# Load slots, threshold updates, index weights, planner costs and the last tile's search in an eight-core encoder layer

**Profiler page.** How to read it: one execution, slowest core, us unless ns; L and a number is a source line. 1 busy time by engine, 2 the same in 40 slices (tenths; PEclk the granted TensorE clock), 3 DMA queues, 4 the chain that set the end, 5 groups by cost and what they waited for, 6 DMA issues and landing times.

```text
span 1300.0 us, 27715 instructions; the slowest of 8 cores (1293.0 to 1300.0 us)
## 1 busy us (share of the span) xinstructions
PE 992.8 (76%) x7908; PEld 534.3 (41%) x7908; DVE 910.8 (70%) x2196; ACT 963.1 (74%) x1704; POOL 326.9 (25%) x766
## 2 busy tenths in 40 slices
PE   2667600999989877896897888889888888777785
PEld 2423200777755434453444443434344434333332
DVE  5377877334346777877888888888888888786531
ACT  2455666655546576796996989898989998996873
POOL 4584020545311233222222222221221111110100
PEclk9756655999989888998998999999999999998998
DMA  8685000977411201101101010101010101000000
GB/s 250 199 258 144 9 0 5 269 206 193 127 62 46 79 10 57 47 15 54 58 2 57 2 58 14 44 23 36 1 57 4 55 2 57 2 17 2 17 1 17
DMA packets 62867, 83.09 MB, mean 64 GB/s; under 512 B 19328, under 2 KB 39552, under 8 KB 62720
## 3 DMA queue, kind: packets, MB, share of 16 engines
q1 hardware_dynamic: 62720, 81.33, 20.8%
HBM read 68.15 MB, written 13.09 MB: 62 GB/s over the span
## 4 chain that ended last, share of the span: by engine, by line
PE 52%; ACT 16%; issue 14%; DVE 10%; DMA 4%; POOL 2%; SPq 1%; DVEq 0%; ACTq 0%; POOLq 0%
PE psx L864 8%; ACT sb_mb L1760 6%; ACT sb_P L1768 5%; PE psx L957 4%; PE psx L1060 4%; PE psx L1062 4%; PE psx L1109 4%; PE psx L1116 3%; PE psx L1050 3%; PE psx L978 3%; PE psx L1051 3%; DVE sb_sc L1414 2%; PE psx L1087 2%; ACT sb_rr L1746 2%; DVE sb_mb L1478 1%
## 5 line engine op out<-in xcount | busy, mean ns | idle before, releaser
L1768 ACT ACTIVATE sb_P<-psx 128x512 bf16<-128x512 f32 x676 | 418.3, 625 | 116.6 <-PE psx L1036 56.6
L1478 DVE TENSOR_SCALAR_CACHE_REDUCE sb_mb<-sb_sc,sb_bis 128x1664 bf16<-128x1664 f32 (+13 forms) x159 | 243.5, 1532 | 77.6 <-POOL sb_bis L1896 75.3
L1746 ACT ACTIVATE sb_rr<-psx,sb_wabs 128x512 f32<-128x512 f32 (+4 forms) x376 | 252.5, 679 | 37.4 <-DVE sb_sc L1414 16.8
L1414 DVE SCALAR_TENSOR_TENSOR sb_sc<-sb_rr,sb_wsgn,sb_sc 128x512 f32<-128x512 f32 (+4 forms) x329 | 229.7, 698 | 28.9 <-ACT sb_rr L1746 14.7
L1760 ACT ACTIVATE sb_mb<-sb_sc,sb_bis 128x2464 bf16<-128x2464 f32 (+14 forms) x145 | 212.7, 1467 | 37.4 <-DVE sb_bis L1497 34.7
L864 PE MATMUL psx<-sb_w_in_b,sb_hT 128*128 128x512 bf16 (+2 forms) x800 | 187.4, 382 | 16.8 <-DVE sb_sga L1316 3.6
L1109 PE MATMUL psx<-sb_KA_ckv,sb_P 128*128 128x129 bf16 x1088 | 106.1, 222 | 43.7 <-ACT sb_P L1768 40.4
L978 PE MATMUL psx<-sb_KT,sb_qiT 128*128 128x512 bf16 (+3 forms) x304 | 109.7, 363 | 20.0 <-ACT sb_rr L1746 14.8
L1109 PEld LDWEIGHTS psx<-sb_KA_ckv,sb_P 128*128 128x128 bf16 x1088 | 74.3, 98 | 117.0 <-issue 96.1
L864 PEld LDWEIGHTS psx<-sb_w_in_b,sb_hT 128*128 128x128 bf16 x800 | 78.4, 103 | 102.2 <-issue 40.1
L1060 PE MATMUL psx<-sb_qbT,sb_KT 128*128 128x512 bf16 x272 | 108.4, 399 | 9.5 <-DVE sb_mb L1507 5.4
(11 more groups left out here) (236 smaller groups left out, 1862.0 us busy)
## 6 DMA issues: line engine op xcount, KB each, us to landing
sb_xb<-xp SPq DMA_DIRECT2D x32, 512.0 KB, 4.1
y_p<-sb_xb SPq DMA_DIRECT2D x16, 512.0 KB, 2.6
sb_cf<-c_ckv SPq DMA_DIRECT2D x24, 256.0 KB, 3.7
sb_cf<-c_k SPq DMA_DIRECT2D x24, 256.0 KB, 4.2
sb_cf<-c_v SPq DMA_DIRECT2D x24, 256.0 KB, 4.6
sb_cf<-c_kidx SPq DMA_DIRECT2D x18, 128.0 KB, 7.5
sb_cf<-w_out SPq DMA_DIRECT2D x4, 512.0 KB, 7.0
sb_xb<-w_out SPq DMA_DIRECT2D x4, 512.0 KB, 7.7
```

Of the source, the lines that this page charges most:

```text
L1414: e.scalar_tensor_tensor(out=dst, in0=rr[no % NRR][:, 0:n], scalar=wsgn[:, h:h + 1], in1=dst, op0=ALU.mult, op1=ALU.add).then_inc(sig("dve ...
L1478: e.tensor_scalar(out=t["mb"][:, 0:nd], in0=t["sc"][:, 0:nd], scalar1=bis[:, 0:1], scalar2=None, op0=ALU.is_ge, op1=ALU.add, accum_out=bis ...
L1746: e.activation(out=rr[no % NRR][:, 0:n], in_=w_bank("dot", key)[:, 0:n], func=AF.Relu, scale=wabs[:, h:h + 1]).then_inc(sig("act_idx", "rr ...
L1768: e.activation(out=Pt[no % 3][0:f["nk"], :], in_=bank(no % 2)[0:f["nk"], :], func=AF.Exp).then_inc(sig("act_att", "P", no), 1)
```

**Starting point.**

| | before |
|---|---|
| time, median of 3 | 1303.47 us |
| profiled execution, its time | 1301.56 us |
| profiled execution, span of the slowest core (3) | 1300.0 us |
| span of the eight cores | 1293.0 to 1300.0 us |
| busy: PE, ACT, DVE, POOL | 992.8, 963.1, 910.8, 326.9 us |

**Reference program.**

```python
dots  = einsum('bthd,bsd->bths', q_idx, k_idx) * IDX_DIM ** -0.5
score = einsum('bths,bth->bts', relu(dots), w_idx)          # 8 index heads
score = where(chunk_admissible, score, -inf)
_, sel = top_k(score, n_top)                                # n_top = 256
logits = q . k[sel] * B_HEAD_DIM ** -0.5 + bias             # softmax, times v[sel]
x = x + concat(o_a * silu(gate_a), o_b * silu(gate_b)) @ w_out
```

**Modification.** Five things. All first eight input-weight loads get slots of their own and are issued at once; to make room the transposed query weights move from the score buffer to the key buffers; the output-weight loads wait for the last input-weight load and for an index-key load. GpSimd updates the threshold after every count in tiles 2 to 14. |w| is multiplied into the index queries on VectorE (g4), so R is a plain relu, and g4 leaves ScalarE. The planner's costs are set to other values (of the table only a part is shown). Tile 15 is counted by both engines at once in every round, as the sample rows are, at 53 to 47, and the sample rows too go from 60 to 40 to 53 to 47.

```diff
-PE_RATE = 2100.0
+PE_RATE = 2390.0
...
-    KA_ckv = sb("KA_ckv", [128, 16, 129], BF16)
-    KA_v = sb("KA_v", [128, 16, 2, 65], BF16)
+    KA_ckv_t = sb("KA_ckv", [128, 2064], BF16)
+    KA_v_t = sb("KA_v", [128, 2080], BF16)
+    KA_ckv = KA_ckv_t[:].rearrange("p (k d) -> p k d", k=16)
+    KA_v = KA_v_t[:].rearrange("p (k g d) -> p k g d", k=16, g=2)
...
+    HALVED = (S, NT - 1)
...
-        m = int(round(0.6 * n / 32.0)) * 32
+        m = int(round(0.53 * n / 32.0)) * 32
...
-        return ("ACT", "DVE") if i == S else ("ACT",) if it % 2 else ("DVE",)
+        return ("ACT", "DVE") if i in HALVED else ("ACT",) if it % 2 else ("DVE",)
 
     def updater(it, i):
 
-        return "POOL" if counters(it, i) == ("ACT",) else "DVE"
+        return "DVE" if i in HALVED else "POOL"
...
-            return {"ACT": 0.14 + width(s_[1:]) / 1100.0}
+            return {"ACT": 0.05 + width(s_[1:]) / 1200.0}
         if k == "A":
-            return {"DVE": 0.22 + width(s_[1:]) / 960.0}
+            return {"DVE": (0.13 if s_[3] else -0.1) + width(s_[1:]) / 960.0 if width(s_[1:]) > 256 else 0.4}
...
-            return {"DVE": 0.9 if s_[2] == S else 0.65} if updater(*s_[1:]) == "DVE" else {"POOL": 0.9}
+            return {"DVE": 0.93 if s_[2] in HALVED else 0.62} if updater(*s_[1:]) == "DVE" else {"POOL": 0.75}
...
-    W_SLOT = [0, 1, 2, 3, 4, 5, 0, 1, 5, 0, 1, 6, 7, 5, 0, 1, 6, 7, 5, 0, 1, 5, 0, 1]
+    W_SLOT = [0, 1, 2, 3, 4, 5, 6, 7, 0, 1, 5, 6, 7, 0, 1, 5, 6, 7, 0, 1, 5, 0, 1, 5]
...
-                        out.append(("ACT", ("R",) + last_idx[pi]))
+                        C("DVE", "g4", pi)
...
-            return ([("POOL", ("wout", m - 2))] if m >= 2 else [("DVE", ("wuv",))] if m == 1 else []) if en == "SP" else [("SP", s_)]
+            if en == "POOL":
+                return [("SP", s_)]
+            return [("POOL", ("wout", m - 2))] if m >= 2 else [("SP", ("ldw", 23)), ("SP", ("kidx", 5, 1))] + ([("DVE", ("wuv",))] if m == 1 else [])
...
-            return {1: [("DVE", ("bias", 1))], 2: [("POOL", ("kidx", 7, 3))]}.get(s_[1], [])
+            return {0: [("SP", ("wout", 7))], 1: [("DVE", ("bias", 1))], 2: [("POOL", ("kidx", 7, 3))]}.get(s_[1], [])
...
-            return [("PE", ("wcB", 3))] if m is None else [(cv_engine(m), ("cvw", m))] if m >= 8 else []
+            return [(cv_engine(m), ("cvw", m))] if m >= 8 else []
...
-    uqT = sc[0:64, 2048:4096].rearrange("p (h j) -> p h j", h=8)
+    uqT = [ka[0:64, 0:2048].bitcast(F32).rearrange("p (h j) -> p h j", h=4) for ka in (KA_ckv_t, KA_v_t)]
...
+        elif name == "g4":
+            ve.wait_ge(*at("ps_g4", i))
+            ve.wait_ge(*at("wabs", i))
+            if before_idx(i) is not None:
+                ve.wait_ge(*at("ps_qiT", before_idx(i)))
+            e.tensor_tensor(out=qi_bt[:].rearrange("p (h d) -> p h d", h=8), in0=w_bank("g4", i).rearrange("p (h d) -> p h d", h=8),
+                            in1=wabs[:].unsqueeze(2).to_broadcast([128, 8, 64]), op=ALU.mult).then_inc(sig("dve_proj", "qi_bt", i), 1)
...
-        elif name == "g4":
-            ac.wait_ge(*at("ps_g4", i))
-            if before_idx(i) is not None:
-                ac.wait_ge(*at("ps_qiT", before_idx(i)))
-            e.activation(out=qi_bt[:], in_=w_bank("g4", i), func=AF.Copy).then_inc(sig("act_proj", "qi_bt", i), 1)
...
-        ac.wait_ge(*at("wabs", i))
         if no >= NRR:
             ac.wait_ge(*at("sc_", rr_at[no - NRR]))
-        e.activation(out=rr[no % NRR][:, 0:n], in_=w_bank("dot", key)[:, 0:n], func=AF.Relu, scale=wabs[:, h:h + 1]).then_inc(sig("act_idx", "rr", key), 1)
+        e.activation(out=rr[no % NRR][:, 0:n], in_=w_bank("dot", key)[:, 0:n], func=AF.Relu).then_inc(sig("act_idx", "rr", key), 1)
...
-        po.wait_ge(*at("sgn", i, it))
-        e.tensor_scalar(out=bis[:, 7:8], in0=bis[:, 4:5], scalar1=n - 2.0 * TOPK + 1.0, scalar2=wid[:, 0, it:it + 1], op0=ALU.is_le,
-                        op1=ALU.mult).then_inc(sig("pool_bis", "d", i, it), 1)
+        if counters(it, i) == ("ACT",):
+            po.wait_ge(*at("sgn", i, it))
+            e.tensor_scalar(out=bis[:, 7:8], in0=bis[:, 4:5], scalar1=n - 2.0 * TOPK + 1.0, scalar2=wid[:, 0, it:it + 1], op0=ALU.is_le,
+                            op1=ALU.mult).then_inc(sig("pool_bis", "d", i, it), 1)
+        else:
+            po.wait_ge(*at("c", i, it))
+            e.tensor_scalar(out=bis[:, 7:8], in0=bis[:, 1:2], scalar1=TOPK - 0.5, scalar2=wid[:, 0, it:it + 1], op0=ALU.is_ge,
+                            op1=ALU.mult).then_inc(sig("pool_bis", "d", i, it), 1)
         po.wait_ge(*at("tw", i, it))
         po.wait_ge(*at("d", i, it))
-        e.tensor_tensor(out=bis[:, 0:1], in0=bis[:, 7:8], in1=bis[:, 6:7], op=ALU.add).then_inc(sig("pool_bis", "t", i, it + 1), 1)
+        dst = bis[:, 3:4] if it == NITER - 1 else bis[:, 0:1]
+        e.tensor_tensor(out=dst, in0=bis[:, 7:8], in1=bis[:, 6:7], op=ALU.add).then_inc(sig("pool_bis", "t", i, it + 1), 1)
...
-        for k in range(6):
+        for k in range(8):
             sp_ldw(sp, k)
         for n in range(4):
             sp_kif(sp, n)
-        for k in range(6, 8):
-            sp_ldw(sp, k)
         e.dma_start(out=wq[0][:, 0:768], in_=d_wuq[0:128, :]).then_inc(sig("ld_wq0", by=16), 16)
         e.dma_start(out=wq[0][:, 768:1024], in_=d_wuk[:, 0:256]).then_inc(sig("ld_wq0", "ld_wq", 0, by=16), 16)
         e.dma_start(out=wq[1][:, 0:768], in_=d_wuq[128:256, :]).then_inc(sig("ld_wq1", by=16), 16)
@@ -1949,8 +1957,6 @@
         kc, c0 = k % 8, 0
         if w_before(k) is not None:
             sp.wait_ge(*at("cv", w_before(k)))
-        elif W_SLOT[k] >= 6:
-            sp.wait_ge(*at("ps_wcomb", 3))
```

More of the change, by code:

```diff
@@ L282, in build_once @@
     READ = {"hT": ("ACT", "hT", "hT"), "g0": ("DVE", "g0c", "kpe_f"), "g1": ("DVE", "g1b", "sga"), "g2": ("ACT", "g2", "qb_bt"),
-            "g3": ("ACT", "g3", "kv_f"), "g4": ("ACT", "g4", "qi_bt"), "g5": ("DVE", "g5b", "sgb"), "kT": ("DVE", "kT", "KT"),
+            "g3": ("ACT", "g3", "kv_f"), "g4": ("DVE", "g4", "qi_bt"), "g5": ("DVE", "g5b", "sgb"), "kT": ("DVE", "kT", "KT"),
             "qpe": ("DVE", "qpe", "qpe_b"), "qp": ("DVE", "qp", "qpeT"), "qb": ("ACT", "qb", "qbT"), "qi": ("DVE", "qi", "qiT"),
@@ L308, in parts @@
             name, i = s_[1:]
[L309 to L315, removed]
+            e = {"x0": {"ACT": 1.04}, "x1": {"DVE": 0.15, "POOL": 0.65}, "x2": {"DVE": 0.66}, "hT": {"ACT": 0.9}, "g0a": {"ACT": 0.62},
+                 "g0b": {"DVE": 0.25, "POOL": 0.65}, "g0c": {"DVE": 2.1, "POOL": 0.6, "SP": 0.2}, "g1a": {"ACT": 0.48}, "g1b": {"DVE": 0.6},
+                 "g5a": {"ACT": 0.48}, "g5b": {"DVE": 0.6}, "g2": {"ACT": 0.48}, "g3": {"ACT": 0.75, "POOL": 0.9, "SP": 0.3},
+                 "g4": {"DVE": 0.65}, "kT": {"DVE": 0.7}, "ql0": {"ACT": 0.48}, "ql1": {"DVE": 0.6}, "qpe": {"DVE": 2.1},
+                 "qp": {"DVE": 0.6}, "qb": {"ACT": 1.17}, "qi": {"DVE": 0.88}, "oT": {"ACT": 0.9}, "uv": {"DVE": 0.6}, "mT": {"ACT": 0.9},
+                 "y0": {"DVE": 0.6}, "y1": {"DVE": 0.6}, "ya": {"ACT": 1.04}, "yb": {"DVE": 0.15, "POOL": 0.65}, "yc": {"DVE": 1.2, "SP": 0.1},
+                 "sob": {"DVE": 0.6}}[name]
             if name == "g3" and has_idx(i):
@@ L328, in parts @@
             n, m, nd = bis_split(s_[2])
-            if s_[2] == S:
+            if s_[2] in HALVED:
                 return {"DVE": 0.3 + nd / 960.0, "ACT": 0.45 + m / 1200.0}
-            return {"ACT": 0.4 + n / 1200.0} if counters(*s_[1:]) == ("ACT",) else {"DVE": 0.2 + n / 960.0}
+            return {"ACT": 0.28 + n / 1200.0} if counters(*s_[1:]) == ("ACT",) else {"DVE": 0.13 + n / 957.0}
         if k == "mask":
@@ L337, in parts @@
             return {"PE": 512.0 * ((2 if u[1] == "m" else 1) + (1 if f["mask"] else 0) + (1 if f["bias"] is not None else 0)) / PE_RATE,
-                    "ACT": 0.57}
+                    "ACT": 0.48}
         if k == "pv":
-            return {"PE": (516 if s_[2] == "m" else 400) / PE_RATE}
+            return {"PE": 0.222 if s_[2] == "m" else 0.12}
         if k == "bu":
-            return {"DVE": 0.9 if s_[2] == S else 0.65} if updater(*s_[1:]) == "DVE" else {"POOL": 0.9}
+            return {"DVE": 0.93 if s_[2] in HALVED else 0.62} if updater(*s_[1:]) == "DVE" else {"POOL": 0.75}
         if k == "cvw":
@@ L346, in parts @@
             return {"SP": 0.2, "POOL": 0.7, "PE": 0.25, kic_engine(s_[2]): 0.5 if s_[2] % 2 == 0 else 0.36}
-        return {"wqs": {"DVE": 2.0}, "wcA": {"PE": 1.1, "ACT": 0.6}, "wcB": {"PE": 1.1, "ACT": 0.6}, "pad": {"POOL": 6.0, "DVE": 0.1},
+        return {"wqs": {"DVE": 2.0}, "wcA": {"PE": 1.1, "ACT": 0.6}, "wcB": {"PE": 1.1, "ACT": 0.6}, "pad": {"POOL": 6.0, "DVE": 0.3},
                 "ldw": {"SP": 0.1}, "wuv": {"DVE": 0.45}, "consts": {"SP": 0.3}, "bw": {"DVE": 0.6}, "mfin": {"DVE": 2.2}, "dfin": {"DVE": 2.2}, "x": {"SP": 0.1}, "y": {"SP": 0.1},
@@ L379, in after @@
             if n == 1:
-                out.append(("PE", ("wcB", 3)))
```

(39 more changed lines are left out.)

**Estimate beforehand.** It took transfers to bound 50 to 100 us, a chain of 19 rounds the sample search, and ScalarE to be busiest in the prompt tiles. 9 + 5 + 7 + 6 + 1 = 28 us, so 1275 us, between 1250 and 1298.

**Effect.** The kernel now needs 2.8% less time.

The changed kernel takes 1266.45 us (median; 1303.45 us before in the same session), a ratio of 0.9717 with a 95% interval of 0.9702 to 0.9732: 37 us less, where 28 were forecast.

A forecast was written before the change was run, and what follows sets the result against it.

The forecast's parts named there:

- The threshold updates moved to GpSimd and the planner's new order: Prompt tiles: 57 us of VectorE freed, rounds some 0.3 us longer but mostly covered; 6 us less for both.
- The relu: Prompt tiles: taking |w| out of ScalarE's relu removes no instruction there; no time of its own was counted.
- the copy of the index queries: Prompt tiles: the copy leaves ScalarE, the busiest engine, some 0.5 us in 14 tiles, 7 us less.
- The opening: Opening: eight output-weight loads leave the crowded 50 to 100 us for the empty 150 to 200 us; 9 us less.
- The sample rows' search: Sample rows: ScalarE's share falls from 2464 to 2176 scores, 0.28 us in each of 19 unhidden rounds; 5 us less.
- The last tile's search: Tile 15: counting by both engines shortens the search by 18 us, mostly hidden by other work; 1 us less.
- The strongest case against: Tiles 2 to 14: ScalarE's exponentials behind counts awaiting GpSimd's slower updates, 3 us in each of 13 tiles; 1314 us.

**Why the time fell, and by more than forecast.**

The main cause is that VectorE no longer updates the search threshold after its own counts in tiles 2 to 14. That update is two instructions of 0.21 us on one number a row, but the second needs the first's result, and the pair took 0.54 us of the engine's time (70 us in 130 rounds). With these updates alone given back to VectorE, and the plan made anew for them, the kernel took 1287.6 us where the changed one takes 1266.5: 21 of the 37 us. The rival was that not the engine's time but the way of the search matters, that is how long it takes from a count to its new threshold. It fell: with GpSimd still updating and the other instructions in the same order, a useless pair of the same two instructions after each VectorE count cost 29 us for 85 us of VectorE, although the new threshold came 0.35 us sooner after the count (median 0.82 us for 1.17). In both runs a third of the time put on VectorE came out at the end.

The forecast was 28 us less, and 37 were measured. Step by step:

- The threshold updates moved to GpSimd and the planner's new order were forecast at 6 us together. This is the step that was wrong in size. It counted 57 us of VectorE and let only a tenth reach the end, having named ScalarE as the busier engine (181.7 against 166.8 of the 200 us from 800 to 1000 us). Measured: 21 us for the updates, and none for the planner's costs, as the kernel planned with the old ones took 1266.4 us. A busy share of 83% had been read as slack. It was not: with the useless pair on VectorE, the waits of TensorE that end with VectorE rose from 22 to 57 us in the prompt tiles, and those of ScalarE from 3 to 12. The pair was also dearer than its two times 219 ns, 0.54 us with the gaps. And it set against this a round longer by 0.3 us, one GpSimd step; measured were 0.06 us (median 1.17 for 1.11 us from a VectorE count to its new threshold), because VectorE's own update had stood behind another piece of work.
- The relu was said to lose no instruction, and the copy of the index queries to leave ScalarE: 7 us. The first half overlooked that the relu also loses an operand. Without the column |w| a relu of 512 columns holds ScalarE 0.48 us where it held it 0.57. With an operand of ones put back the kernel took 1273.1 us, 6.7 us more. This is what the Trainium skill, page "ScalarE: Activation LUTs", section "What ACT_TABLE_LOAD costs", states: an operand that is a column in memory, instead of an immediate, adds about 93 ns to an activation. The trace agrees, with 92 ns from start to start in the median. What the copy's move to VectorE did was not run alone. That 7 us were forecast and 6.7 found is luck: they come from another part of the change than the one that was priced.
- The opening was forecast at 9 us. Too high, and the place was wrong: with the opening put back the time was 5 us longer. The output weights were to move into the empty stretch from 150 to 200 us. They were issued from 75 to 112 us (43 to 105 us before), after the last input weights, and the transfers' share from 150 to 200 us is 0.00. Transfers in the first 50 us ran at 278 GB/s, for 210 with the opening put back.
- The sample rows' search was forecast at 5 us. Too high. From the start of the last sample relu to the mask it took 77.0 us before and 74.9 after. ScalarE's count got 0.24 us shorter (2347 to 2107 ns), but VectorE's, which was to take about as long, got 0.30 us longer (1945 to 2246 ns) and is now the one that ends a round: VectorE had waited 8.4 us for ScalarE in the 19 rounds, and no more than that could be gained. Only the traces show this; it was not run alone.
- The last tile's search was forecast at 1 us, as other work hides it. Right: counted in turns again the time was the same, 1266.7 us, though the last mask came 12 us later.
- The strongest case against, exponentials behind counts that wait for GpSimd, did occur: ScalarE's counts waited 36 us for the update where they had waited 15.5. It was outweighed by the time that VectorE got back, as giving the updates back to VectorE cost 21 us all the same.

Put back one at a time, updates, operand and opening make 33 of the 37 us. The other 4 were not told apart. They may lie in the sample search and the copy, or in the parts' working together.

**What to carry to other kernels.**

Price a small dependent update by the engine time from the end of the work before it to the start of the work after it, not by its busy time, and ask of each busy engine what the kernel pays for one more microsecond on it: here a third of a microsecond on VectorE, and a fifth on ScalarE (6.7 us for 34), although in the prompt tiles of the changed kernel VectorE was 79% busy and ScalarE 83%. A cheap way to ask is to add instructions whose results nobody uses and leave the order alone. Compare an engine's instructions by start to start, and look in the operand names for columns that could be multiplied in earlier, on a smaller tile.

**What the runs showed of the hardware.**

- GpSimd's update step slows beside VectorE's additions of two tiles from memory. In the changed kernel the compare on one number a row had a median of 298 ns after ScalarE's counts and 399 ns after VectorE's. What VectorE ran meanwhile tells the two apart: after VectorE's counts, 70 of the 130 compares had such an addition beside them for at least half of their time, with a median of 654 ns; the others had one of 299. After ScalarE's counts it was 21 of 117, with 509 ns. Where VectorE ran the useless pair instead, all 130 compares after its counts took 288 to 317 ns. GpSimd's timeline after a VectorE count, and what VectorE ran then, in the kernel after:

```profile
705.20 0.65 POOL L1901 TENSOR_SCALAR sb_bis<-sb_bis,sb_wid 128x1 f32<-128x1 f32 x1 [1.39 <-DVE sb_mb L1488]
706.00 0.60 POOL L1906 TENSOR_TENSOR sb_bis<-sb_bis 128x1 f32<-128x1 f32 x1
```

```profile
704.94 1.60 DVE L1424 SCALAR_TENSOR_TENSOR sb_sc<-sb_rr,sb_wsgn,sb_sc 128x512 f32<-128x512 f32 x2
```

  Both steps ran while VectorE added two tiles from memory. The Trainium skill, page "GPSIMD Engine Reference", section "1. Specifications", has GpSimd share its memory interfaces with VectorE, with contention when VectorE reads two inputs there. The trace agrees, with 654 ns for 299.
- A recorded ScalarE duration creeps up in a row of instructions that queue: the exponential of 512 columns is recorded with 0.59 to 0.62 us in the lines above while it starts every 0.48 us.
